# x by quarters, one slab for forget and time-step columns, time-step tables inside the first head pair

## What was changed

The forget columns (3 copies of 8) and the time-step columns (1 copy of 32, at rows 96 to 127) go into one slab of 128 columns, with one Exp whose scale and bias differ by row (`softplus(-f)` and `softplus(dt)`). x is loaded by quarters, four pieces each, and the queue holds: q, k of head 0, quarter 0, v, z of pair 0 in four pieces, quarters 1 and 2, the combined slab, q, k of head 1, quarter 3, constants. The matmuls follow that order and use all 8 banks in turn. The time-step rows are copied to `dt0` (in the place of `qT2`, `kT2`), and their scans, transposes and tables are made by a generator that the first 60 attention steps advance. The old load of x and the old stage of all 8 banks, with its transposes, are gone.

```diff
-    plan.append(("f", f))
-    plan.append(("dt", dtc))
+    for i in range(32):
+        fd[96 + i] = DT0 + i
+    plan.append(("fd", fd))
...
-    slab_f, bs_f = load_slab("f")
-    slab_dt, bs_dt = load_slab("dt")
-    for kc in range(16):
-        p.dma("pool", [(xT_bf[:, :, kc, :], xTv[:, kc, :].rearrange("p (q w) -> p q w", q=4))], "xT%d" % kc,
-              writes=[b_xT[q][kc] for q in range(4)])
+    def load_xq(q):
+        for k4 in range(4):
+            ks = slice(4 * k4, 4 * k4 + 4)
+            p.dma("pool", [(xT_bf[:, q, ks, :], xTv[:, ks, q * 512:(q + 1) * 512])], "xT%d%d" % (q, k4),
+                  writes=b_xT[q][ks])
...
+    load_qk(0)
+    load_xq(0)
+    load_vz(0, True)
+    load_xq(1)
+    load_xq(2)
+    p.dma("pool", [(fd_slab[:, :, :], ...)], "fd", writes=[b_fd])
+    load_qk(1)
+    load_xq(3)
+    p.dma("pool", [(mask4_bf[:, :], cp("mask4")), (ones_bf[:, :], cp("ones")), (selA_bf..., cp("selAneg"))],
+          "constb2", writes=[b_const])
...
-    for kc in range(16):
-        for u in range(8):
-            sl_, bs_ = (slab_f, bs_f) if u < 4 else (slab_dt, bs_dt)
-            g4 = u % 4
-            MM(banks[u][:, :], sl_[:, kc, 0:128], xT_bf[:, g4, kc, :],
-               kc == 0, kc == 15, [bs_, b_xT[g4][kc]], [bkb[u]])
...
+    def start_q(q, qk0, vz_, lock):      # jobs: 2 of q, k (head 0), 4 tiles of v, z; each its own bank
+        if lock:                         # all jobs advance together, piece by piece of x
+            for k4 in range(3):
+                for job in jobs:
+                    for kc in range(4 * k4, 4 * k4 + 4):
+                        one(job, kc)
+            for job in jobs:
+                for kc in range(12, 16):
+                    one(job, kc)
+                ev(job)
...
+    start_q(0, True, False, True)
+    start_q(0, False, True, True)
+    start_q(1, True, True, True)
+    start_q(2, True, True, True)
+    for q in range(3):
+        start_fd(q)                      # 16 matmuls, one Exp
+    for q in range(3):
+        start_qk1(q)                     # 32 matmuls
+    start_fd(3)
+    ACT(SP[:, :], SP[:, :], AF.Ln, [b_SP], [b_SP], bias=1.0)
...                                      # scan to Gf, split to Fst
+    start_q(3, True, False, False)
...                                      # 16 transposes of Gf, G_tok
+    start_q(3, False, True, False)
...                                      # G_off, e_q
+    load_vz(1)
+    load_qk(2)
+    start_qk1(3)
+    load_qk(3)
+
+    def gen_dt():
+        bk = nextP()
+        for c in range(16):
+            TR(banks[bk][:, c * 32:(c + 1) * 32], dt0[0:32, c * 128:(c + 1) * 128], ident_f[0:32, 0:32],
+               [b_dt0, b_const], [bkb[bk]], signal=(c == 15))
+        CPY("dve", fl(dt_tok), banks[bk][:, :], [bkb[bk]], [b_dtt])
+        yield
...                                      # dt0 *= A; 16 transposes; 16 scans in 4 parts; store acs_d;
...                                      # 16 transposes; 16 ones-matmuls; Exp, Ln and products, in parts
...
             E_act(i)
+            if i % 2 == 1 and i < 60:
+                next(dtgen, None)
```

More of the change, by code:

```diff
@@ L199, in slab_plan @@
     plan = []
-    f = [-1] * 128
-    dtc = [-1] * 128
+    fd = [-1] * 128
     for r in (0, 32, 64):
         for i in range(8):
-            f[r + i] = F0 + i
-        for i in range(32):
-            dtc[r + i] = DT0 + i
-    plan.append(("f", f))
-    plan.append(("dt", dtc))
+            fd[r + i] = F0 + i
+    for i in range(32):
+        fd[96 + i] = DT0 + i
+    plan.append(("fd", fd))
     for hp in range(4):
@@ L272, in make_cpack @@
     put("selAneg", selA.reshape(128, -1))
-    bf = np.zeros((128, 1), np.float32)
-    dtb = np.zeros((128, 1), np.float32)
-    alog = np.zeros((128, 1), np.float32)
+    pr = np.zeros((128, 3), np.float32)
     for r in (0, 32, 64):
[L277 to L280, removed]
+        pr[r:r + 8, 0] = b_forget
+        pr[r:r + 8, 1] = -1.0
+    pr[96:128, 0] = dt_bias
+    pr[96:128, 1] = 1.0
+    pr[0:32, 2] = a_log
+    put("prm3", pr)
     put("dskip", np.tile(d_skip[None, :], (128, 1)))
@@ L410, in SILU2 @@
         STT("dve", outap, tv, 1.0, pv, ALU.add, ALU.mult, [b_tt[k]] + list(reads), writes)
-    p.dma("pool", [(ident_bf[:, :], cp("ident")), (mask4_bf[:, :], cp("mask4")), (ones_bf[:, :], cp("ones")),
-                   ], "constbf", writes=[b_const])
+    p.dma("pool", [(ident_bf[:, :], cp("ident"))], "constbf", writes=[b_const])
     p.dma("sp", [(ident_f[:, :], cp("ident")), (ones_f[:, :], cp("ones", 0, 128)), (prm[:, 0:3], cp("prm3")),
[L415 to L425, removed]
-    slab_f, bs_f = load_slab("f")
-    slab_dt, bs_dt = load_slab("dt")
-    xTv = xT.rearrange("(kc p) l -> p kc l", p=128)
-    for kc in range(16):
-        p.dma("pool", [(xT_bf[:, :, kc, :], xTv[:, kc, :].rearrange("p (q w) -> p q w", q=4))], "xT%d" % kc,
-              writes=[b_xT[q][kc] for q in range(4)])
+                 ], "constf", writes=[b_const, b_prm])
+    b_dsk = Buf("dskip")
+    p.dma("sp", [(dskip[:, :], cp("dskip"))], "dskip", writes=[b_dsk])
+    TS("dve", dskip[:, :], dskip[:, :], 0.5, None, ALU.mult, None, [], [b_dsk])
+    xTv = xT.rearrange("(kc p) l -> p kc l", p=128)
+    def load_xq(q):
[3 more added lines that the diff above has]
+                  writes=b_xT[q][ks])
     m0 = mem.mark()
@@ L446, in build_program @@
     vz_slab = mem.alloc([128, 16, 512], BF16, "vz_slab")
-    b_vz = Buf("vz")
+    b_vz4 = [Buf("vz%d" % i) for i in range(4)]
     pbank = [0]
@@ L452, in nextP, with load_vz @@
         return pbank[0] % 2
-    def load_vz(hp):
+    def load_vz(hp, pieces=False):
         o, W = woffs["vz%d" % hp]
         src = wpack[:, o:o + 16 * W].rearrange("p (kc w) -> p kc w", w=W)
-        p.dma("pool", [(vz_slab[:, :, :], src)], "vz", writes=[b_vz])
+        if pieces:
+            for k4 in range(4):
+                ks = slice(4 * k4, 4 * k4 + 4)
+                p.dma("pool", [(vz_slab[:, ks, :], src[:, ks, :])], "vzp%d" % k4, writes=[b_vz4[k4]])
+        else:
+            p.dma("pool", [(vz_slab[:, :, :], src)], "vz", writes=b_vz4)
     def load_qk(h):
@@ L462, in load_qk, with vz_mm, vz_evac, qk_mm @@
         p.dma("pool", [(slabs[h % 2][:, :, :], src)], "slab%d" % (h % 2), writes=[b_slab[h % 2]])
+    def vz_mm(bk, t, kc):
+        MM(banks[bk][:, :], xtile(kc, t), vz_slab[:, kc, :], kc == 0, kc == 15,
+           [b_vz4[kc // 4], b_xT[t // 4][kc]], [bkb[bk]])
+    def vz_evac(bk, hp, t):
+        vs, k = hp % 2, t % 2
+        CPY("act", vp[vs][:, t, :, 0:128], banks[bk][:, 0:256].rearrange("p (a b) -> p a b", a=2),
+            [bkb[bk]], [b_vp[vs]])
+        ACT(ttb[k][:, 0:256], banks[bk][:, 256:512], AF.Tanh, [bkb[bk]], [b_tt[k]], scale=0.5)
+        STT("dve", gz[vs][:, t, :], ttb[k][:, 0:256], 1.0, banks[bk][:, 256:512], ALU.add, ALU.mult,
+            [b_tt[k], bkb[bk]], [b_gz[vs]])
+    def qk_mm(bk, h, j, g4, kc):
+        MM(banks[bk][:, :], slabs[h % 2][:, kc, j * 128:(j + 1) * 128], xT_bf[:, g4, kc, :],
+           kc == 0, kc == 15, [b_slab[h % 2], b_xT[g4][kc]], [bkb[bk]])
+    def qk_evac(bk, h, j, g4):
+        hs = h % 3
+        if j == 0:
+            ACT(qT[hs][:, g4 * 512:(g4 + 1) * 512], banks[bk][:, :], AF.Copy, [bkb[bk]], [b_q[hs]], scale=SCALE)
+        else:
+            CPY("dve", kT[hs][:, g4 * 512:(g4 + 1) * 512], banks[bk][:, :], [bkb[bk]], [b_k[hs]])
     def gen_vz(hp):
-        vs = hp % 2
         for t in range(16):
@@ L468, in gen_vz @@
             for kc in range(16):
-                MM(banks[bk][:, :], xtile(kc, t), vz_slab[:, kc, :],
-                   kc == 0, kc == 15, [b_vz, b_xT[t // 4][kc]], [bkb[bk]])
+                vz_mm(bk, t, kc)
                 if kc % 4 == 3 and kc < 15:
                     yield
[L473 to L478, removed]
+            vz_evac(bk, hp, t)
             yield
     def gen_qk(h):
-        slab, bs = slabs[h % 2], b_slab[h % 2]
-        hs = h % 3
         for j in range(2):
@@ L487, in gen_qk @@
                 for kc in range(16):
-                    MM(banks[bk][:, :], slab[:, kc, j * 128:(j + 1) * 128], xT_bf[:, g4, kc, :],
-                       kc == 0, kc == 15, [bs, b_xT[g4][kc]], [bkb[bk]])
+                    qk_mm(bk, h, j, g4, kc)
                     if kc % 4 == 3 and kc < 15:
                         yield
[L492 to L496, removed]
+                qk_evac(bk, h, j, g4)
                 yield
@@ L508, in build_program @@
     m1 = mem.mark()
+    for i in (1, 2):
+        qT.append(mem.alloc([128, L], BF16, "qT%d" % i))
+        kT.append(mem.alloc([128, L], BF16, "kT%d" % i))
+    m2 = mem.mark()
+    dt0 = nc.alloc_sbuf_tensor_at("dt0", [128, L], F32, offset=mem.offs["qT2"])
+    SP = mem.alloc([128, L], F32, "SP")
     Gf = mem.alloc([128, L], F32, "Gf")
-    dtA = mem.alloc([128, L], F32, "dtA")
     r1 = mem.alloc([128, L], F32, "r1")
     tmpb = mem.alloc([128, L], BF16, "tmpb")
-    b_G = Buf("G"); b_r1 = Buf("r1"); b_tmpb = Buf("tmpb")
```

(183 more changed lines are left out.)

## The program it belongs to

```python
proj = x @ w_in                                   # (b, 2048, 10280)
q, k, v, f_logit, z_att, z_ssd, xbc, dt_raw = jnp.split(proj, ...)
# attention, 8 heads of 128: F is the running sum of the forget gates
log_f = jax.nn.log_sigmoid(f_logit + b_forget)    # (b, l, 8)
att = fox_attention(q, k, v, log_f)               # softmax(q.k*scale + F[t] - F[s]), causal
att = att * jax.nn.silu(z_att)
# Mamba-2, 32 heads of 64, 8 groups, chunks of 128
xbc = jax.nn.silu(causal_depthwise_conv(xbc, conv_w, conv_b))
dt = jax.nn.softplus(dt_raw + dt_bias)            # (b, l, 32)
A = -jnp.exp(a_log)
y = ssd_chunked(xs, dt, A, Bm, Cm)                # a_cs = cumsum(dt * A) in each chunk
y = gated_group_rmsnorm(y + d_skip * xs, z_ssd, ssd_norm_w)
x = layer_norm(alpha * x + concat([att, y]) @ w_out, ln_g, ln_b)
```

## Where the time went without the edit

| | |
|---|---|
| time, median of 3 runs | 2060.69 us (2059.54 to 2063.54) |
| the profiled execution | 2062.07 us, span 2060.5 us on the slowest core |
| spans of the 8 cores | 2047.1 to 2060.5 us |
| TensorE (PE) busy | 1890.6 us, 92% of the span |
| VectorE (DVE), ScalarE (ACT), GpSimd (POOL) busy | 48%, 38%, 26% |
| chain that ended last | PE 81%, DVE 5%, ACT 4%, DMA 3%, issue 3% |
| PE busy, tenths, first 8 of 40 slices of 51.5 us | 3 4 6 9 9 9 9 9 |
| DMA engines busy, same slices | 9 9 0 2 2 4 4 2 |

### Its profile

One profiled execution on the slowest core, in us unless ns is written; L12 is line 12 of the kernel. 1 busy time (PEld: TensorE's weight loads), 2 busy tenths in 40 slices (PEclk: granted clock), 3 DMA queues, 4 the chain that ended last, 5 costly groups with the idle time before them and its releaser, 6 DMA issues.

```text
span 2060.5 us, 36071 instructions; the slowest of 8 cores (2047.1 to 2060.5 us)
## 1 busy us (share of the span) xinstructions
PE 1890.6 (92%) x12374; PEld 1054.6 (51%) x12374; DVE 998.5 (48%) x2242; ACT 780.0 (38%) x1918; POOL 545.9 (26%) x728
## 2 busy tenths in 40 slices
PE   3469999999999987999999999999999997999997
PEld 1125444544544545566666666666665663444443
DVE  0131122222222233576767676676766675555555
ACT  0211143344344355455555555555554551000000
POOL 3000000000000000455655555555555552000000
PEclk9878999999999999999999999999999999999998
DMA  9902244254280150142433424252526345443431
GB/s 136 144 6 41 40 61 67 42 75 70 37 110 9 26 103 14 47 93 71 86 86 67 98 65 107 63 109 63 106 68 162 103 136 193 155 156 124 154 128 62
DMA packets 96949, 179.59 MB, mean 87 GB/s; under 512 B 29144, under 2 KB 55928, under 8 KB 89856
## 3 DMA queue, kind: packets, MB, share of 16 engines
q0 software_dynamic: 22944, 68.72, 21.2%
q1 hardware_dynamic: 73824, 108.56, 17.7%
HBM read 216.32 MB, written 42.22 MB: 125 GB/s over the span
## 4 chain that ended last, share of the span: by engine, by line
PE 81%; DVE 5%; ACT 4%; another core or an unknown queue 3%; DMA 3%; issue 3%; SPq 1%; POOL 0%; DVEq 0%; ACTq 0%; POOLq 0%
PE bank L340 80%; PE bank L343 1%; ACT P L352 1%; ACT tt L352 1%; DVE MT_r L356 1%; DMA abc_r<-acs_d 1%; DMA w_out_bf<-wob 1%; DVE xt L366 1%; ACT vp L371 1%; DMA mixs<-ysm_r 1%; SPq L111 1%; DMA cbg_f<-cpack 0%; DVE atg L366 0%; DVE acsT L571 0%
## 5 line engine op out<-in xcount | busy, mean ns | idle before, releaser
L340 PE MATMUL bank<-xT_bf,slab 128*128 128x512 bf16 x2176 | 516.0, 384 | 41.7 <-DMA xT_bf<-xT 39.8
L340 PEld LDWEIGHTS bank<-xT_bf,slab 128*128 128x128 bf16 x2176 | 208.8, 99 | 277.0 <-issue 63.2
L340 PE MATMUL bank<-vz_slab,xT_bf 128*128 128x512 bf16 x1024 | 245.4, 384 | 48.8 <-DVE gz L366 33.2
L340 PE MATMUL bank<-w_out_bf,mb 128*128 128x512 bf16 x1024 | 236.0, 383 | 0.5 <-DMA w_out_bf<-wob 0.5
L340 PE MATMUL bank<-xT_bf,slab_r 128*128 128x512 bf16 x1024 | 235.7, 380 | 0.0
L352 ACT ACTIVATE dec_r<-abc_r,nb_tok 128x128 bf16<-128x128 f32 x512 | 205.0, 400 | 35.5
L352 ACT ACTIVATE tt<-bank 128x512 f32<-128x512 f32 (+1 forms) x256 | 139.0, 543 | 144.1 <-PE bank L340 137.0
L356 POOL TENSOR_TENSOR t_r<-t_r,xd_r 128x256 f32<-128x256 f32 x120 | 99.6, 830 | 352.3 <-DVE t_r L356 338.0
L340 PEld LDWEIGHTS bank<-vz_slab,xT_bf 128*128 128x128 bf16 x1024 | 98.4, 99 | 158.1 <-issue 58.9
L340 PEld LDWEIGHTS bank<-w_out_bf,mb 128*128 128x128 bf16 x1024 | 100.8, 99 | 122.3 <-issue 5.6
L356 POOL TENSOR_TENSOR abc_r<-abc_r,mask 128x512 f32<-128x512 f32 x128 | 149.1, 1165 | 16.6 <-DMA abc_r<-acs_d 16.0
(11 more groups left out here) (149 smaller groups left out, 2701.1 us busy)
## 6 DMA issues: line engine op xcount, KB each, us to landing
abc_r<-acs_d SPq DMA_DIRECT2D x128, 256.0 KB, 3.6
slab<-wpack POOLq DMA_DIRECT2D x20, 1024.0 KB, 10.1
xt<-x_tok SPq DMA_DIRECT2D x16, 1024.0 KB, 6.1
out<-xt SPq DMA_DIRECT2D x64, 256.0 KB, 2.5
wob<-w_out POOLq DMA_DIRECT2D x24, 512.0 KB, 23.8
slab_r<-wpack POOLq DMA_DIRECT2D x12, 1024.0 KB, 9.3
mb<-mixs SPq DMA_DIRECT2D x16, 768.0 KB, 5.3
xT_bf<-xT POOLq DMA_DIRECT2D x16, 512.0 KB, 36.3
```

Source lines behind the costliest of these rows:

```text
L340: return p.op("pe", lambda e: e.matmul(outap, lhsT, rhs, start=start, stop=stop), reads, writes, signal)
```

## Measured

Run time went down by 3.6%.

The kernel before took 2062.11 us in the median and the changed one 1991.26 us; the ratio is 0.9641, with a 95% interval from 0.9594 to 0.9688. The forecast was 1986 us, 8 in 10 between 1970 and 2004.

The account below looks back on a forecast made before the run. The prediction took TensorE to be limited by waiting, not its work, in the first 248 us. 96 us gained less 8 and 13 us given back left 75 us, hence 1986 us, 8 in 10 between 1970 and 2004.

Parts of the forecast that it names:

- transfers no longer limit, since 13 us of loading feed 21 us of matmuls: Start, x loading: each later x quarter (2.1 MB, 13 us) feeds 96 matmuls (21 us), so TensorE is not held by loads.
- The second cause: Start, 92 to 120 us: TensorE has 6 busy us of 28, held by VectorE splits and scans ahead of the first gate evacuation.
- The start of attention: End of the start stage: first attention exponential set at 152 us instead of 248.4 us, 96 us gained.
- The forecast's count: Start: attention needs 576 matmuls against 640 before; at 3.46 us per sixteen about 125 us, from 22 us ending near 147 us.
- What was given back: Head pair 0: 8 us waiting for the next v, z slab and 13 us of time-step work, taken off the 96 us.
- The wait for the next value slab: After the last value tile (about 145 us): slab needs 13 us plus latency, only 7 us of q, k work between; about 8 us.
- The time-step tables: Head pair 0, bound by TensorE: time-step transposes and ones-matmuls move in and take turns in two projection banks; estimated 13 us.
- the two terms: Head pair 0: the late v, z slab (8 us) and the time-step transposes and ones-matmuls (13 us), together 21 us.
- The way to the other side: Piecewise start: TensorE stays at 0.38 us per matmul, taking back 95 of 96 us, kernel about 2080 us; slower given 0.03.

## Looking back

### Why the prediction was right, and where it was off

The forecast was a gain of 75 us; the medians differ by 71 us, the profiled spans by 73.8 us.

**The main cause of the gain is the order in which data arrive.** x now comes by quarters, each of which gives TensorE more work (96 matmuls, 21 us) than the next quarter takes to load (13 us). With the loads alone put back to channel blocks of all quarters, attention started at 196.7 us instead of 154.7, the waits for x rose from 18.1 to 54.3 us, and the kernel took 2032.0 us instead of 1991.3: 41 of the 71 us between the kernels. That is what the changed kernel loses without this order, since its matmuls go by quarters and had no other work. The kernel before had some, the forget and time-step columns; its waits for x were 39.8 us, so against it they fell by 21.7 us. The step "transfers no longer limit, since 13 us of loading feed 21 us of matmuls" was right: from 29 us to 126 us the changed kernel's TensorE has no wait.

**The second cause was named rightly too:** in the kernel before a VectorE chain of scans and splits stood ahead of the first gate evacuation, and TensorE stood still for 22.7 us. With the chain alone spread between the value tiles, attention of the old kernel started 23.2 us earlier and the kernel took 2038.7 and 2040.3 us, about 23 us less.

**The start of attention came 2.7 us late; that it was so close was partly luck.** The forecast was 152 us; it came at 154.7 us, 93.7 us earlier than before. The forecast added 22 us to the first data, 125 us of matmuls and 5 us for gaps and transposes. Measured were 16.8 us to the first data, 133.5 us in which TensorE was busy and 4.4 us of further waits: 5 us less and 8 us more than set, which nearly cancel. Most of the 8 us are slow matmuls. The first 24 took 8.30 us, where 24 at the pace of the forecast take 5.2 us, and behind a wait of 2.1 us for the scan of the forget gates the granted clock was 0.50 (128.2 to 134.0 us), so that 64 matmuls took 16.46 us. With the value tiles of the last quarter moved ahead of that wait, the same 64 took 13.98 us and attention started at 151.5 us:

```profile
129.97 16.46 PE L338 MATMUL bank<-vz_slab,xT_bf 128*128 128x512 bf16 x64
...
120.52 13.98 PE L338 MATMUL bank<-vz_slab,xT_bf 128*128 128x512 bf16 x64
```

The first line is the changed kernel, the second the one with the tiles moved.

The forecast's count went by matmuls (576 instead of 640, at 3.46 us for 16) behind the first data, so it held a third idle stretch without naming it: 15.5 us between the last logits and the first value tile. There the trace of the kernel before shows the logits' Exp waiting for a VectorE operation on its bias, and that one for the last transfer of the queue, which landed at 85.7 us:

```profile
85.68 0.15 DVE L361 TENSOR_SCALAR prm<-prm 128x1 f32<-128x1 f32 x1 [64.97 <-DMA selA<-cpack]
...
87.77 3.03 ACT L352 ACTIVATE Gf<-bank,prm 128x512 f32<-128x512 f32 x4 [0.35 <-DVE prm L361]
89.38 8.61 PE L340 MATMUL bank<-vz_slab,xT_bf 128*128 128x512 bf16 x32 [15.54 <-ACT Gf L352]
```

The value slab itself, issued at 17.3 us, needed 66.5 us and landed at 83.8 us. The last logits ended at 73.8 us, so about 12 of the 15.5 us are again the order of loads, and the rest is the work on the bias and the first Exp. That reading is from the trace; no run tried the bias alone. Nor was the combined slab tried alone: its 64 matmuls fewer are 14 us by the same count.

**What was given back was 23.5 us, where 8 + 13 = 21 us were forecast; one part was set too small and the other too large.** The wait for the next value slab, which is requested only when the last value tile ends, was 8.6 us (8 forecast). But the term left out what follows it: TensorE came back at half clock. In the 9 us behind the wait the granted clock was 0.50 (1.2 of 2.4 GHz), and four matmuls took 1.86 us that took 1.02 us when the slab was requested earlier. With the last value tiles moved ahead of other matmuls, so that the request came 12 us earlier, the wait was 0.3 us, the first 20 attention steps took 50.8 us instead of 63.3, and the kernel took 1974.8 us. So the late slab cost 12.6 us, not 8. The Trainium skill, "TensorE: Matmul & The Clock Gate" (Part 1: The HAM clock gate), says that the throttled state is the default and that activity releases it; the 0.50 behind the idle stretch and the 1.00 from 180 to 200 us agree.

The time-step tables cost 10.9 us inside head pair 0 (13 forecast). That was measured with the earlier slab, as the growth of the pair over the 159.9 us of the kernel before. With the tables put ahead of attention instead, pair 0 took 162.2 us, which bears this out, attention started 28.5 us later, and the kernel took 1997.8 and 2001.1 us: their place inside attention gains only 7 to 10 us, because the wait for the slab would have covered part of them. That the total of the two terms fits (23.5 and 21 us) is again partly luck: one is 4.6 us above its forecast, the other 2.1 us below.

**The way to the other side did not happen.** A TensorE that stays slow while it is fed in pieces would have cost 95 us. The first 24 matmuls were slow (0.35 us each); after that the granted clock was 1.00 up to 119 us, with 64 matmuls in 13.97 us (0.22 us each).

### What to carry to other kernels

Split a large input along the dimension that lets each piece be used by as many weights as possible, and put the weights between the pieces so that the matmuls on one piece last longer than the load of the next; the idle time of the load then shrinks to that of the first piece (here 16.8 of 18.1 us). Issue long vector work behind the evacuations that release banks, or between them. When such a change moves a stage to the front, look at what was requested "early enough" only because the old stage was slow: here the next slab, whose late request cost 12.6 us.

### What was not expected of the hardware

The same ones-matmuls of the time-step tables (32 records in the trace) took 7.01 us in the kernel before, where a wait of 4.3 us stood in front of them and the granted clock was 0.50, 7.04 us with the tables ahead of attention (behind a wait of 8.99 us and 16 transposes, at a clock of 0.50 too), and 3.71 us inside head pair 0, where the clock was 1.00:

```profile
183.07 7.01 PE L340 MATMUL bank<-dtA_tok,ones_f 128*128 128x32 f32 x32 [4.30 <-DVE dtA_tok L372]
...
211.26 3.71 PE L338 MATMUL bank<-nb_tok,ones_f 128*128 128x32 f32 x32
```

The first line is the kernel before, the second the changed one. This small work thus cost nearly twice outside the dense stream of attention. The wait alone does not explain it: in the kernel before, the clock had fallen at 174.5 us, among the 64 transposes ahead of the wait; the first 16 of them took 1.15 us and the last 16 took 1.89 us. Why it fell there no run shows.

These two forms of the pieces moved at nearly the same rate: x went at 164 GB/s in blocks that wrote all four quarters of a channel block, and at 165 GB/s in pieces of one quarter and four blocks.
